# Taking the features of an MLP tile with a step of four

### What is the reference?

```python
def sq_relu_mlp(h, w_up, w_down):
    return jnp.square(jax.nn.relu(h @ w_up)) @ w_down

# in each layer i
    ff = sq_relu_mlp(rms_norm(h, gains[2]), mlp_w_up[i], mlp_w_down[i])
    h = h + rms_norm(ff, gains[3])
```

### Which lines change?

In the up projection, tile m of a group of 512 features was features 128m to 128m + 127. Now it is features m, m + 4, m + 8, ..., so the stationary operand is read from SBUF with a step of four fp32 values. Partition p of hidden tile 4g + m then holds feature 512g + 4p + m, and the rows of w_down are loaded in the same order: partition p gets rows 4p to 4p + 3 of a block of 512, where it got rows p, 128 + p, 256 + p and 384 + p. The hidden sum is the same, in another order. The retention and DeltaNet projections are as before.

```diff
-            def stream(start, groups, w, chunks, col0=0):
+            def stream(start, groups, w, chunks, col0=0, stepped=False):
...
-                rows = w.rearrange("(k p) n -> p k n", p=P)
+                if stepped:
+                    rows = w.rearrange("(g p k) n -> p g k n", p=P, k=CK)
+                else:
+                    rows = w.rearrange("(g k p) n -> p g k n", p=P, k=CK)
...
-                    sp.dma_start(w_raw[:, j % 2, :, :], rows[:, j * CK:(j + 1) * CK, cols])\
+                    sp.dma_start(w_raw[:, j % 2, :, :], rows[:, j, :, cols])\
...
-                    stream(down, 2, mlp_w_down[layer, half * FF // 2:(half + 1) * FF // 2, :], 4)
+                    stream(down, 2, mlp_w_down[layer, half * FF // 2:(half + 1) * FF // 2, :], 4, stepped=True)
...
-                mm = slice(m * P, (m + 1) * P)
+                mm = slice(m, GC, 4) if stepped else slice(m * P, (m + 1) * P)
...
-                        part(c, j, 0, 2, m, True, act_hi, act_lo, early, fresh=m == 0, slot=slots[j])
+                        part(c, j, 0, 2, m, True, act_hi, act_lo, early, fresh=m == 0, slot=slots[j],
+                             stepped=b % 2 == 1)
...
-                        groups(up, 4, 2, True, act_hi, act_lo)
+                        groups(up, 4, 2, True, act_hi, act_lo, stepped=True)
...
                         begin(2 * layer + 1)
-                        rest(up, 4)
+                        rest(up, 4, stepped=True)
```

More of the change, by code:

```diff
@@ L402, in three, with part @@
                 return pe.matmul(dst, sta_lo, mov_hi, start=False, stop=last)
-            def part(c, j, parity, chunks, m, features_out, a_hi, a_lo, tokens=slice(0, T), fresh=False, slot=None):
+            def part(c, j, parity, chunks, m, features_out, a_hi, a_lo, tokens=slice(0, T), fresh=False, slot=None,
+                     stepped=False):
                 hi, lo = HI[j % 2 if slot is None else slot], LO[j % 2 if slot is None else slot]
-                mm = slice(m * P, (m + 1) * P)
+                mm = slice(m, GC, 4) if stepped else slice(m * P, (m + 1) * P)
                 dst = bank[4 * parity + m][:, tokens] if features_out else bank[4 * parity + m][:, :]
@@ L419, in part, with group @@
                 return done
-            def group(c, parity, chunks, features_out, a_hi, a_lo, aside={}, tiles=None):
+            def group(c, parity, chunks, features_out, a_hi, a_lo, aside={}, tiles=None, stepped=False):
                 for j in range(chunks):
@@ L428, in group @@
                     for m in range(4):
-                        done = part(c, j, parity, chunks, m, features_out, a_hi, a_lo, fresh=m == 0)
+                        done = part(c, j, parity, chunks, m, features_out, a_hi, a_lo, fresh=m == 0, stepped=stepped)
                         if j == chunks - 1:
@@ L492, in tail, with groups @@
                     one(3, j)
-            def groups(start, n, chunks, features_out, a_hi, a_lo):
+            def groups(start, n, chunks, features_out, a_hi, a_lo, stepped=False):
                 g0, c0, _ = start
@@ L499, in pair @@
                 def pair(i):
-                    group(i * (2 * chunks) + c0, 0, chunks, features_out, a_hi, a_lo)
+                    group(i * (2 * chunks) + c0, 0, chunks, features_out, a_hi, a_lo, stepped=stepped)
                     if g0 or i:
                         pe.wait_ge(emptied, i * 8 + 4 * g0)
-                    group(i * (2 * chunks) + (c0 + chunks), 1, chunks, features_out, a_hi, a_lo)
+                    group(i * (2 * chunks) + (c0 + chunks), 1, chunks, features_out, a_hi, a_lo, stepped=stepped)
                 if n == 2 or not g0:
@@ L534, in begin @@
                     for m in range(4):
-                        part(c + 2, j, 1, 2, m, True, act_hi, act_lo, early, fresh=m == 0, slot=slots[2 + j])
+                        part(c + 2, j, 1, 2, m, True, act_hi, act_lo, early, fresh=m == 0, slot=slots[2 + j],
+                             stepped=b % 2 == 1)
                     if j == 0:
@@ L543, in begin @@
                         for m in range(4):
-                            done = part(c + 2 * g, j, g, 2, m, True, act_hi, act_lo, late, slot=slots[2 * g + j])
+                            done = part(c + 2 * g, j, g, 2, m, True, act_hi, act_lo, late, slot=slots[2 * g + j],
+                                        stepped=b % 2 == 1)
                             if j:
@@ L550, in begin, with rest @@
                             within()
-            def rest(start, n):
+            def rest(start, n, stepped=False):
                 g0, c0, _ = start
@@ L556, in rest @@
                     pe.wait_ge(emptied, 4 * (g0 + i - 1))
-                    group(c0 + 2 * i, i % 2, 2, True, act_hi, act_lo)
+                    group(c0 + 2 * i, i % 2, 2, True, act_hi, act_lo, stepped=stepped)
             def retention():
```

### Where does the old version spend its time?

One profiled execution on the slowest core, in us unless ns is written; L12 is line 12 of the kernel. 1 busy time (PEld: TensorE's weight loads), 2 busy tenths in 40 slices (PEclk: granted clock), 3 DMA queues, 4 the chain that ended last, 5 costly groups with the idle time before them and its releaser, 6 DMA issues.

```text
span 1584.2 us, 19948 instructions
## 1 busy us (share of the span) xinstructions
PE 1499.9 (95%) x7801; PEld 1271.3 (80%) x7801; DVE 672.4 (42%) x1186; ACT 539.7 (34%) x934; POOL 627.9 (40%) x276
## 2 busy tenths in 40 slices
PE   6999999989999999999998999848999999999997
PEld 6988888558898888888888888648987988888886
DVE  3550011671456200440455689973657551024223
ACT  5223233232343222321345556335225322232221
POOL 5254444103453444444452333225324443444442
PEclk9999999999999999999999999969999999999999
DMA  6223323302242223232331122101003323233231
GB/s 245 82 80 106 106 80 105 107 0 80 82 133 80 82 105 98 89 106 92 95 113 54 54 80 80 53 1 54 28 1 98 102 80 107 84 102 106 80 106 54
DMA packets 66509, 134.30 MB, mean 85 GB/s; under 512 B 3617, under 2 KB 3969, under 8 KB 66177
## 3 DMA queue, kind: packets, MB, share of 16 engines
q1 hardware_dynamic: 64016, 125.90, 24.4%
q10 hardware_dynamic: 2416, 7.33, 1.3%
HBM read 131.13 MB, written 2.10 MB: 84 GB/s over the span
## 4 chain that ended last, share of the span: by engine, by line
PE 80%; DVE 14%; ACT 2%; issue 1%; POOL 1%; DMA 1%; ACTq 0%; SPq 0%; DVEq 0%
PE bank L400 24%; PE bank L401 24%; PE bank L402 24%; DVE tmp L1699 2%; PE bank L582 2%; DVE gq L1599 1%; POOL side_lo L305 1%; DVE block_x L1701 1%; PE bank L783 1%; PE bank L677 1%; PE bank L568 1%; DVE mix L1388 1%; ACT w_hi L899 1%; DMA w_raw<-in_ret_w_in_dram 1%; DVE act_lo L1414 1%
## 5 line engine op out<-in xcount | busy, mean ns | idle before, releaser
L305 POOL TENSOR_TENSOR w_lo<-w_raw,w_hi 128x1024 fp32r<-128x1024 f32 x210 | 515.9, 2479 | 765.0 <-ACT w_hi L899 764.9
L899 ACT ACTIVATE w_hi<-w_raw 128x1024 fp32r<-128x1024 f32 x210 | 210.6, 1052 | 494.3 <-PE bank L402 449.5
L400 PE MATMUL bank<-act_hi,w_hi 128*128 128x512 f32 (+1 forms) x832 | 300.0, 361 | 7.8 <-DVE act_lo L1414 7.3
L402 PE MATMUL bank<-act_hi,w_lo 128*128 128x512 f32 (+1 forms) x832 | 298.4, 359 | 0.0
L401 PE MATMUL bank<-act_lo,w_hi 128*128 128x512 f32 (+1 forms) x832 | 298.4, 359 | 0.0
L401 PE MATMUL bank<-w_lo,hid_hi 128*128 128x512 f32 x480 | 189.0, 394 | 0.0
L1519 DVE TENSOR_TENSOR relu_sq<-relu 128x512 f32<-128x512 f32 x64 | 48.8, 763 | 328.8 <-ACT relu L922 328.3
L400 PE MATMUL bank<-w_hi,hid_hi 128*128 128x512 f32 x480 | 188.2, 392 | 0.0
L402 PE MATMUL bank<-w_hi,hid_lo 128*128 128x512 f32 x480 | 186.4, 388 | 0.0
L400 PEld LDWEIGHTS bank<-act_hi,w_hi 128*128 128x128 f32 x832 | 159.0, 191 | 31.5 <-DVE act_lo L1414 8.8
L402 PEld LDWEIGHTS bank<-act_hi,w_lo 128*128 128x128 f32 x832 | 158.8, 191 | 22.5
(11 more groups left out here) (257 smaller groups left out, 2270.1 us busy)
## 6 DMA issues: line engine op xcount, KB each, us to landing
w_raw<-in_mlp_w_up_dram SPq DMA_DIRECT2D x32, 1024.0 KB, 5.9
w_raw<-in_mlp_w_down_dram SPq DMA_DIRECT2D x32, 1024.0 KB, 5.1
w_raw<-in_ret_w_in_dram SPq DMA_DIRECT2D x24, 1024.0 KB, 5.1
w_raw<-in_gdn_w_in_dram SPq DMA_DIRECT2D x16, 1024.0 KB, 5.4
w_raw<-in_ret_w_out_dram SPq DMA_DIRECT2D x8, 1024.0 KB, 5.1
gains<-in_norm_gains_dram ACTq DMA_DIRECT2D x8, 512.0 KB, 6.4
w_raw<-in_gdn_w_out_dram SPq DMA_DIRECT2D x4, 1024.0 KB, 5.8
resid<-in_x_dram SPq DMA_DIRECT2D x4, 512.0 KB, 9.3
```

What stands on the lines that cost most here:

```text
L305: nc.gpsimd.tensor_tensor(LO[slot][:, kt, :], w_raw[:, raw, kt, :], HI[slot][:, kt, :].bitcast(F32), ALU.subtract).then_inc(w_ready, 1)
L400: pe.matmul(dst, sta_hi, mov_hi, start=first, stop=False)
L402: return pe.matmul(dst, sta_lo, mov_hi, start=False, stop=last)
L899: act.activation(HI[raw if slot is None else slot][:, kt, :], w_raw[:, raw, kt, :], ACT.Copy)\
```

### What were the times without the change?

| | before |
|---|---|
| time, median of 3 (lowest to highest) | 1588.44 us (1586.6 to 1589.64) |
| the profiled execution: time / span | 1586.04 us / 1584.2 us |
| granted TensorE clock, mean | 0.983 |
| busy: PE / PEld / DVE / ACT / POOL | 1499.9 / 1271.3 / 672.4 / 539.7 / 627.9 us |
| w_up chunk: transfers, size, issue to landing | 32, 1024 KB, 5.9 us |
| w_down chunk: transfers, size, issue to landing | 32, 1024 KB, 5.1 us |
| mean DMA rate | 85 GB/s |

### What did the forecast say?

The prediction took TensorE to bound the MLP stages. With 0 us removed and 0 to 8 us added, likeliest 0.5, it forecast 1589 us, range 1585 to 1668; a half-rate load would give about 1663 us.

### Did it help?

Run time went up by 5.8%.

The kernel got slower: 1680.66 us median (1678.09 to 1682.57) against 1587.68 us for the kernel before, a ratio of 1.0582 (95% interval 1.0569 to 1.0594), or +93 us. The predicted range ended at 1668 us.

A forecast was written before the change was run, and what follows sets the result against it.

The forecast's parts named there:

- What bounds the kernel: MLP stages: TensorE bounds them, busy 1499.9 of 1584.2 us, with up-projection matmuls following each other without a gap.
- If its columns still arrive in 0.118 us, nothing shows: Up-projection strided loads stay hidden: 0 us removed, 0 to 8 us added, likeliest 0.5 us.
- The rival, a load at half rate: Up-projection strided loads at most 0.236 us each: 102 us added at most, about 74 with a 0.107 us pace; one in four.
- 1152 loads beside 512-column matmuls: Up projection, within the half-rate case: 0.010 us added on each of 1152 loads, part of the 102 us upper sum.
- Nothing here can make it faster beyond scatter: Whole kernel: no gain expected from the change; faster given a chance of 0.05.
- the argument that the new order of the w_down rows is off the path: w_down transfers keep 2 KB pieces and land in 5.1 us, while a chunk feeds 10.8 us of matmuls.

### Why was the prediction wrong?

The kernel became 93 us slower because a weight load with a step of four fp32 values is ready only every 0.233 us, and the up projection has 768 such loads beside matmuls that need 0.118 us. With the step kept there alone the kernel was 83 us slower than before; with the step kept only beside the 1152 matmuls of 512 columns it was 10 us slower.

- What bounds the kernel: right. TensorE runs almost without gaps in the up projection, so each ns added to its spacing reaches the end. The term is 768 x (0.233 - 0.118) = 88 us, and the two stages grew by 83 us together. About 2.5 us fell into waits for activations and low parts that TensorE had there before (0.9 and 0.5 us in layer 0, 0.6 and 0.5 us in layer 1) and no longer has. Another 1.4 us fell into 15 matmuls of layer 1 that took 0.213 us before as well, at a granted clock of 0.52. The rest of the difference was not taken apart.
- The cost of a strided load: "If its columns still arrive in 0.118 us, nothing shows", given as the likeliest case, is the step that failed. The rows of before could not bear it. They have no strided load, and a contiguous load hidden behind its neighbour shows only that it is no slower than 0.118 us, not how much room is left. The strided load took 0.233 us, which left 512-column matmuls almost alone and doubled the spacing of the 256-column ones.
- The rival, a load at half rate, was priced at 74 to 102 us from the same rows, and the measured 93 us lies inside. Its pace bound of 0.236 us was met by 0.233, in part by luck: the bound doubles the spacing of the matmuls, while no run shows the pace of a contiguous load by itself, and with a step of three the load came every 0.175 us, which no switch to half rate gives. The rival got one chance in four, and the range ended at 1668 us, short of the rival's own upper sum of 1588 + 102 = 1690 us. A range that means to hold a rival must reach the rival's bound and not stop at its cheaper estimate.
- 1152 loads beside 512-column matmuls: the rival's 0.010 us each is what was measured (0.235 - 0.2265 = 0.0085 us), but not for the reason given. The sum took it from a load pace of 0.236 us; a step of two, whose loads keep up with 0.120 us, lengthens the 512-column spacing nearly as much (0.233 to 0.2355 us). Whether the load's own 0.233 us adds anything at step four is not shown.
- "Nothing here can make it faster beyond scatter": held, and so did the argument that the new order of the w_down rows is off the path. With that order alone the ratio was 0.9999 (0.9989 to 1.0008), though a chunk landed in 5.9 us for 5.1.

On the mechanism: with steps of two, three, four and eight, run one by one, the 256-column stage ran at 0.120, 0.175, 0.233 and 0.2415 us per matmul. A load of 128 values touches 64, 96, 128 and 128 pieces of 16 bytes at these steps, and 0.233 x 96 / 128 = 0.175 us. So up to step four the time goes with the pieces touched, 1.8 ns each (0.233 us / 128); the 0.117 us that this gives for step two is too near the matmul's own 0.118 us to be seen. At a granted clock of 0.50 the loads with step four still came every 0.233 us, so this time does not go with TensorE's clock. The Trainium skill's page "SBUF — State Buffer", section "Specifications (TRN2)", gives 16-byte lines of which at least two hits each are needed for full bandwidth, and says that each cross to a new line pays a penalty, without its size. The runs agree in that step two is free beside 256-column matmuls and step four is not, and step three, with two hits in a third of its pieces, lies between. The need for two hits, taken as a switch, all slow or all fast, does not fit the 0.175 us; a penalty for each new line does.

### What carries over to other kernels?

A hidden weight load has a pace of its own that the trace shows only as "no slower than this": before changing how the stationary operand is read, ask what the load would need and compare it with the shortest matmul beside it, here the 256-column ones. Keep an fp32 stationary operand contiguous in SBUF: even a step of two cost this kernel 11 us. Put a permutation that is wanted into the DMA, as the w_down rows took theirs for nothing, or, which no run here tried, into the layout of a tensor that is written anyway. Read TensorE by the starts of neighbouring matmuls, since its busy share was full both with 255 and with 139 matmuls in 30 us.

### What did the runs show of the hardware?

- Steps of two, three and four in the stationary operand lengthened the spacing of 512-column matmuls from 0.2265 to between 0.233 and 0.2355 us, and a step of eight to between 0.245 and 0.247 us. With step two the load was far from being the limit: it kept up with 256-column matmuls every 0.120 us. Beside 256-column matmuls a step of two cost 0.002 us at most. Why a hidden load slows the long matmul beside it stays open.
- A load with step four is ready every 0.233 us at a granted clock of 0.50 and at 1.00 alike. Contiguous 256-column matmuls went from 0.118 to 0.213 us at the lower clock, so there the step cost only 0.02 us a matmul.
- The record of a load does not give its pace: 0.33 us at a pace of 0.233, 0.27 us at 0.175, and 0.19 us where the pace is 0.118 us or better. At a granted clock of 0.52 a contiguous load has a record of 0.33 us too, at a pace of 0.213 us. Records of successive loads overlap.
- From step four to step eight, with 128 pieces touched in both, the 256-column pace still rose from 0.233 to 0.2415 us. What the distance adds there was not taken apart.
